# A decoder layer on eight cores: the first norm's rows of six groups loaded transposed and scaled in place

**Trace summary.** How to read it: one execution, slowest core, us unless ns; L and a number is a source line. 1 busy time by engine, 2 the same in 40 slices (tenths; PEclk the granted TensorE clock), 3 DMA queues, 4 the chain that set the end, 5 groups by cost and what they waited for, 6 DMA issues and landing times.

```text
span 2152.8 us, 39548 instructions; the slowest of 8 cores (2131.9 to 2152.8 us)
## 1 busy us (share of the span) xinstructions
PE 2022.6 (94%) x12448; PEld 1008.5 (47%) x12448; DVE 1102.6 (51%) x2167; ACT 970.3 (45%) x2101; POOL 146.9 (7%) x247
## 2 busy tenths in 40 slices
PE   3778999999999999999999999999999999999898
PEld 1334445544555445554455445454455444554443
DVE  4266445563555635556466536555355644455434
ACT  2444354344645455553443345443654436544312
POOL 2000000000000000000000000000000000000000
PEclk8998999999999999999999999999999999999999
DMA  9978759994577632336244633346233543234342
GB/s 206 198 133 217 167 117 188 189 239 158 141 196 187 207 134 93 127 128 216 108 147 154 222 125 110 127 143 211 99 137 129 179 156 124 103 118 148 130 146 116
DMA packets 90192, 332.13 MB, mean 154 GB/s; under 512 B 7480, under 2 KB 47816, under 8 KB 61328
## 3 DMA queue, kind: packets, MB, share of 16 engines
q0 software_dynamic: 70480, 243.62, 41.6%
q1 hardware_dynamic: 19520, 85.98, 11.7%
HBM read 322.32 MB, written 50.33 MB: 173 GB/s over the span
## 4 chain that ended last, share of the span: by engine, by line
PE 77%; DMA 8%; DVE 6%; ACT 5%; issue 5%; ACTq 0%; DVEq 0%; SPq 0%; POOLq 0%
PE pbank L943 20%; PE pbank L935 18%; PE pbank L763 8%; PE pbank L899 5%; PE pbank L801 5%; PE pbank L909 4%; PE pbank L767 3%; PE pbank L927 3%; PE pbank L812 3%; DMA sb_wsl<-w_in 2%; PE pbank L757 2%; DMA sb_wsl<-w_out 2%; DMA wcopy<-sb_VA 1%; DMA sb_wsl<-w_xkv 1%; DMA wcopy<-sb_wsl 1%
## 5 line engine op out<-in xcount | busy, mean ns | idle before, releaser
L1014 ACT ACTIVATE sb_PT<-pbank 128x512 bf16<-128x512 f32 (+3 forms) x640 | 327.9, 532 | 435.8 <-DVE pbank L1191 323.3
L935 PE MATMUL pbank<-sb_hAC,sb_wsl 128*128 128x512 bf16 (+2 forms) x2112 | 455.9, 362 | 4.3 <-DVE sb_hAC L1137 2.1
L943 PE MATMUL pbank<-sb_wsl,sb_big 128*128 128x512 bf16 x1152 | 269.1, 380 | 7.7 <-DVE sb_big L1296 7.6
L935 PEld LDWEIGHTS pbank<-sb_hAC,sb_wsl 128*128 128x128 bf16 x2112 | 187.3, 98 | 186.5 <-issue 23.0
L1284 DVE SCALAR_TENSOR_TENSOR sb_x<-pbank,sb_stat,sb_x 128x512 f32<-128x512 f32 x256 | 191.2, 749 | 162.2 <-PE pbank L943 161.6
L1296 DVE TENSOR_TENSOR sb_big<-sb_rtmp 128x512 bf16<-128x512 bf16 x256 | 108.9, 425 | 318.1 <-ACT sb_rtmp L1082 317.5
L1082 ACT ACTIVATE sb_rtmp<-pbank 128x512 bf16<-128x512 f32 x256 | 152.2, 596 | 193.3 <-PE pbank L935 190.8
L801 PE MATMUL pbank<-sb_QTx,sb_KTx 73*128 73x512 bf16 (+3 forms) x640 | 219.6, 352 | 2.0 <-DVE sb_S_f L1235 0.9
L943 PE MATMUL pbank<-sb_kmT,sb_big 128*128 128x512 bf16 x896 | 207.2, 379 | 0.0
L763 PE MATMUL pbank<-sb_hAC,sb_wsl 128*128 128x512 bf16 x800 | 195.7, 403 | 5.7 <-DMA sb_wsl<-w_in 3.3
L812 PEld LDWEIGHTS pbank<-sb_VA,sb_PT 128*128 128x128 bf16 x2176 | 143.2, 98 | 105.7 <-issue 17.3
(11 more groups left out here) (166 smaller groups left out, 2239.5 us busy)
## 6 DMA issues: line engine op xcount, KB each, us to landing
sb_wsl<-wcopy POOLq DMA_DIRECT2D x146, 1024.0 KB, 5.9
sb_kmT<-wcopy POOLq DMA_DIRECT2D x45, 1024.0 KB, 5.7
wcopy<-sb_wsl SPq DMA_DIRECT2D x19, 1024.0 KB, 9.7
out<-sb_x SPq DMA_DIRECT2D x32, 512.0 KB, 7.1
sb_x<-x SPq DMA_DIRECT2D x28, 512.0 KB, 9.0
sb_xt<-x SPq DMA_DIRECT2D x27, 512.0 KB, 5.9
sb_wsl<-w_up POOLq DMA_DIRECT2D x12, 1024.0 KB, 17.3
sb_kmT<-w_down POOLq DMA_DIRECT2D x8, 1024.0 KB, 15.7
```

Source lines behind the costliest of these rows:

```text
L935: i = e.matmul(bank[:, c0:c1], wk[:, k, cb * 128:(cb + 1) * 128], hAC[:, HC, k, c0:c1], start=k == 0, stop=k == 7)
L943: i = e.matmul(bank[:, :], big[:, k, tsl], wk[:, k, :], start=k == 0, stop=k == 7)
L1014: e.activation(PT[:, j.n % 4, j.c:512], bank[:, j.c:512], AF.Exp).then_inc(S["ex.act"], 1)
```

**Old kernel.**

| | us |
|---|---|
| median of 3 runs (2142.1 to 2147.8) | 2142.78 |
| the profiled execution's own time | 2154.39 |
| its span on the slowest core (2131.9 to 2152.8 over cores) | 2152.8 |
| TensorE busy, slowest core | 2022.6 (94%) |
| VectorE busy | 1102.6 (51%) |
| ScalarE busy | 970.3 (45%) |
| moved by DMA | 332.13 MB, mean 154 GB/s |

**Task.**

```python
def rms_norm(x, g):
    xf = x.astype(jnp.float32)
    y = xf * lax.rsqrt(jnp.mean(xf * xf, axis=-1, keepdims=True) + EPS)
    return (y * g.astype(jnp.float32)).astype(x.dtype)
...
        h = rms_norm(x, norm_mix[l])
        proj = h @ w_in[l]
        qa, ka, va, qg, kg, vg, glr, rg = jnp.split(proj, offsets, axis=-1)
        o_a = moba_attention(...)          # block-sparse attention, 8 heads
        o_g = gla_chunked(...)             # gated linear attention, 4 heads
        o_g = rms_norm(o_g, g_norm[l]).reshape(B, T, G_WIDTH) * jax.nn.silu(rg)
        x = x + jnp.concatenate([o_a, o_g], axis=-1) @ w_out[l]
        h = rms_norm(x, norm_xattn[l])
        ...                                # cross-attention, 4 heads, 256 memory tokens
        h = rms_norm(x, norm_mlp[l])
        x = x + jnp.square(jax.nn.relu(h @ w_up[l])) @ w_down[l]
    return rms_norm(x, norm_final)
```

**Change tried.** For groups 3 to 8, a DMA on GpSimd's queue loads the group's 512 rows transposed from a second input `xT` (the same values, transposed on the host), converting float32 to bf16, straight into `hAC[:, HA]`, issued after the slab load that waits for group i's last gate projection. The untransposed rows are still loaded tile by tile into `xt`, where ScalarE squares and sums them (`xq`); one logarithm and one exponential serve all four tiles (`xr`). The 512 reciprocal roots are written to memory and read back as a broadcast to 128 partitions (`rbc`). VectorE scales the eight feature slices in place by gain and root (`xh`), two after each of four steps of the filler's last tile. The filler loses its two waiting steps for each tile. Groups 1 and 2, and the other norms, stay.

```diff
--- before.py
+++ after.py
@@ -69,9 +69,10 @@
         self.known = {}
         self.uses = {}
         self.tile_use = {}
-        self.x_last = 0
+        self.x_first = self.x_last = 0
         self.mlp_norm = [0] * TT
         self.late = []
+        self.rest_end = {}
 
     def n_of(self, kind):
         return self.count.get(kind, 0)
@@ -195,7 +196,7 @@
             j.at = 16 * (loads + 1)
             j.xn = last
             P.tile_use[buf] = (loads + 1, j.n + 1)
-            P.x_last = P.tile_use.get("xt", (0, 0))[1]
+            P.x_first, P.x_last = P.tile_use.get("xt", (0, 0))
         return j
 
     def norm2(gain, dst, t):
@@ -255,6 +256,7 @@
         w = P.slab("w_in", 2576)
         for cb in range(4):
             P.add("rp", bank=P.pool(), frees=("rp.act",), w=w, c=cb, **a)
+        P.rest_end[w] = i
 
     def attention(i):
 
@@ -322,6 +324,11 @@
         def sums(t):
             P.add("gb", bank=P.pool(), frees=("gb.act",), **a[t])
 
+        def scaled(n):
+            if norms:
+                for k in range(2 * n, 2 * n + 2):
+                    P.add("xh", s=(i + 1) // NG, g=(i + 1) % NG, c=k)
+
         gates(0)
         yield False
         sums(0)
@@ -329,6 +336,10 @@
         for t in range(4):
             P.add("gq", **a[t])
             yield False
+            if norms:
+                P.add("xq", s=(i + 1) // NG, g=(i + 1) % NG, t=t)
+                if t == 3:
+                    P.add("xr", s=(i + 1) // NG, g=(i + 1) % NG)
             yield False
             P.add("gk", bank=P.pool(), frees=("gk.act",), **a[t])
             P.add("gc", bank=P.pool(), frees=("gc.dve",), **a[t])
@@ -337,30 +348,33 @@
                 gates(t + 1)
             P.add("ge", bank=P.pool(), frees=("ge.dve",), **a[t])
             yield False
+            if t == 3:
+                scaled(0)
             j = P.add("gd", bank=P.pool(), **a[t])
             ob = j.b
             yield False
+            if t == 3:
+                scaled(1)
             if t < 3:
                 sums(t + 1)
             P.add("gr", **a[t])
             P.add("gs", **a[t])
             yield False
+            if t == 3:
+                scaled(2)
             P.add("gn", b=ob, **a[t])
             P.release(ob, ("gn.dve", P.n_of("gn")))
             yield False
             P.add("gf", bank=P.pool(), frees=("gf.dve",), **a[t])
-            if norms:
-                norm1("x", (i + 1) // NG, (i + 1) % NG, t)
-                yield True
-                yield True
-                norm2(0, HA, t)
+            if t == 3:
+                scaled(3)
             yield False
 
     def filler(i):
         norms = 0 < i < ngrp - 1
         if i >= ngrp:
             return Filler(iter(()), 0, iter(()), 0, totals.get(i))
-        return Filler(attention(i), 8 * (4 * (i % NG) + 4) + 3, linear(i, norms), 2 + 4 * (10 if norms else 8), totals.get(i))
+        return Filler(attention(i), 8 * (4 * (i % NG) + 4) + 3, linear(i, norms), 2 + 4 * 8, totals.get(i))
 
     def memory_products(slot, between):
 
@@ -585,7 +599,7 @@
             project_rest(i, between, (lambda: f.slot(1, 0)) if ci < 0 else (lambda: f.slot(0.5, 0)))
         if i == ngrp - 1:
             for t in range(3):
-                P.add("xpre", t=t, at=P.x_last)
+                P.add("xpre", t=t)
         if ci < 0:
             def next_norm(k):
                 if k % 2 == 1 and k < 8:
...
+    xT_d = dt("xT", [nseq, D, T])
...
+    rs_d = dt("rs", [G], kind="Internal")
...
+        rbc = sb("rbc", [128, G], F32)
+        xst = sb("xst", [128, 12], F32)
...
@@ -757,7 +775,9 @@
                         i = e.transpose(pbh[j.b][:, k * 128:(k + 1) * 128], xn[:, j.n % 2, k * 128:(k + 1) * 128], ident_b[:])
                     i.then_inc(S["norm2.pe"], 1)
                 elif j.kind in ("qp", "kp", "gp", "rp"):
-                    if j.kind == "qp":
+                    if j.kind == "qp" and gi >= 2:
+                        e.wait_ge(S["xh.dve"], 8 * (gi - 1))
+                    elif j.kind == "qp":
                         e.wait_ge(S["norm2.dve"], j.xn)
                     for k in range(8):
                         i = e.matmul(bank[:, :], wk[:, k, j.c * 128:(j.c + 1) * 128], hAC[:, HA, k, :], start=k == 0, stop=k == 7)
@@ -1039,6 +1059,16 @@
                     e.activation(gs[:, 4:8], gs[:, 0:4], AF.Ln, bias=EPS, scale=1.0 / 128).then_inc(S["gln.act"], 1)
                     e.wait_ge(S["gln.act"], j.n + 1)
                     e.activation(gs[:, 8:12], gs[:, 4:8], AF.Exp, scale=-0.5).then_inc(S["gr.act"], 1)
+                elif j.kind == "xq":
+                    e.wait_ge(S["xt"], 16 * (P.x_first + j.n + 1))
+                    if j.t == 0 and gi > 2:
+                        e.wait_ge(S["rsw"], 16 * (gi - 2))
+                    e.activation(xt[:, :], xt[:, :], AF.Square, accum_out=xst[:, j.t:j.t + 1]).then_inc(S["xq.act"], 1)
+                elif j.kind == "xr":
+                    e.wait_ge(S["xq.act"], 4 * (j.n + 1))
+                    e.activation(xst[:, 4:8], xst[:, 0:4], AF.Ln, bias=EPS, scale=1.0 / D).then_inc(S["xln.x"], 1)
+                    e.wait_ge(S["xln.x"], j.n + 1)
+                    e.activation(xst[:, 8:12], xst[:, 4:8], AF.Exp, scale=-0.5).then_inc(S["xr.act"], 1)
                 elif j.kind == "gs":
                     e.wait_ge(S["ge.dve"], j.n + 1)
                     e.copy(S_b[:, :, :], S_f[:, :, :]).then_inc(S["gs.act"], 1)
@@ -1132,6 +1162,12 @@
                         if j.src == "first" and j.n >= 2:
                             e.wait_ge(S["norm2.pe"], j.n - 1)
                         e.tensor_scalar(xn[:, j.n % 2, :], src, stat[:, sl + 2:sl + 3], None, ALU.mult).then_inc(S["xn.dve"], 1)
+                elif j.kind == "xh":
+                    if j.c == 0:
+                        e.wait_ge(S["xraw"], 16 * (gi - 1))
+                        e.wait_ge(S["rsb"], 16 * (gi - 1))
+                    e.scalar_tensor_tensor(hAC[:, HA, j.c, :], hAC[:, HA, j.c, :], gains[0][:, j.c:j.c + 1], rbc[:, :],
+                                           ALU.mult, ALU.mult).then_inc(S["xh.dve"], 1)
                 elif j.kind == "norm2":
                     e.wait_ge(S["norm2.pe"], j.n + 1)
                     e.tensor_tensor(hAC[:, j.dst, :, j.col:j.col + 128], pbh[j.b].rearrange("p (a b) -> p a b", b=128),
@@ -1337,11 +1373,25 @@
                     e.wait_ge(S["vw.dve"], 8 * j.c + 4 * (j.s + 1))
                     e.dma_start(out=wcopy_d[P.known["vw", (j.s, j.c)]],
                                 in_=keep_vw[j.c, j.s]).then_inc(S[("keepA", "keepB", "keepD", "keepA")[2 * j.c + j.s]], 16)
+                elif j.kind == "xq":
+                    if j.n == 0:
+                        e.wait_ge(S["xn.dve"], P.x_last)
+                    else:
+                        e.wait_ge(S["xq.act"], j.n)
+                    t0 = j.g * G + j.t * 128
+                    e.dma_start(out=xt[:, :], in_=x_d[j.s, t0:t0 + 128, :]).then_inc(S["xt"], 16)
+                elif j.kind == "xr":
+                    e.wait_ge(S["xr.act"], j.n + 1)
+                    e.dma_start(out=rs_d.rearrange("(t p) -> p t", p=128), in_=xst[:, 8:12]).then_inc(S["rsw"], 16)
+                    e.wait_ge(S["rsw"], 16 * (j.n + 1))
+                    if j.n:
+                        e.wait_ge(S["xh.dve"], 8 * j.n)
+                    e.dma_start(out=rbc[:, :], in_=rs_d.unsqueeze(0).to_broadcast([128, G])).then_inc(S["rsb"], 16)
                 elif j.kind == "xpre":
                     if j.t < 2:
                         e.wait_ge(S["rp.pe"], 4 * NG * nseq)
                     elif j.t == 2:
-                        e.wait_ge(S["xn.dve"], j.at)
+                        e.wait_ge(S["xq.act"], 4 * (NG * nseq - 2))
                     else:
                         e.wait_ge(S["gq.dve"], 4 * NG * nseq)
                     t0 = T - G + j.t * 128
@@ -1388,6 +1438,12 @@
                 if name == "w_xqT":
                     dst = dst.rearrange("p a b -> p (a b)").rearrange("p (k d) -> p k d", d=D)
                 e.dma_start(out=dst, in_=src).then_inc(S["w%d" % slot], 16)
+                if 0 < P.rest_end.get(last, 0) < NG * nseq - 1:
+                    nx = P.rest_end[last] + 1
+                    e.wait_ge(S["rp.pe"], 4 * nx)
+                    c0 = nx % NG * G
+                    e.dma_start(out=hAC[:, HA], in_=xT_d[nx // NG].rearrange("(k p) t -> p k t", p=128)[:, :, c0:c0 + G]
+                                ).then_inc(S["xraw"], 16)
 
         with nc.allow_non_contiguous_dma(reason="strided weight / constant loads"):
             with nc.Block() as block:
@@ -1487,6 +1543,7 @@
     for c in range(NCORES):
         m = dict(shared)
         m["x"] = np.ascontiguousarray(x[c * nseq:(c + 1) * nseq])
+        m["xT"] = np.ascontiguousarray(x[c * nseq:(c + 1) * nseq].transpose(0, 2, 1))
         m["mem"] = np.ascontiguousarray(mem[c * nseq:(c + 1) * nseq])
         in_maps.append(m)
```

(4 more changed lines are left out.)

**Forecast.** TensorE, busy for 94% of the span, was taken to bound the kernel where the change acts; 2142.8 less 15.2 us of transposes and 2 us of waits gave about 2126 us, range 2113 to 2146.

**After the run.** The kernel now needs 6.6% more time.

The change made the kernel slower. The changed kernel takes 2289.24 us (median of 5 runs, 2285.05 to 2291.76) against 2147.8 us for the kernel before beside it; the ratio is 1.0659, 95% interval 1.0636 to 1.0682, or about 141 us. The profiled execution's spans over the cores are 2280.1 to 2284.6 us, and the granted TensorE clock is 0.951 to 0.955.

A forecast was written before the change was run, and what follows sets the result against it.

The forecast's parts named there:

- 15.2 us of transposes: TensorE, first norm of groups 3 to 8: 192 of 800 transposes go, taking 15.2 of their 63.3 us busy.
- 2 us of its waits: TensorE's waits for normalized rows, 6.1 us in the stretch shared with the other norms: 2 us taken to go.
- the roots' trip through memory: Two small transfers before the first scaling, given several filler steps of lead, about 15 us by estimate.
- The strongest way to a slower kernel: Converting loads delay slabs or a late broadcast stalls VectorE: 8 us in six groups, about 2174 us; slower by over 0.3%: 0.14.
- The gain of 17 us: Whole kernel: 15.2 and 2 us off 2142.8 us, to about 2126 us; chance of faster by over 0.3% was 0.72.
- VectorE's balance: VectorE loses 24 evictions and 24 scalings, 47 us, and gains 48 scalings, 29 us; that relief lies off the path.
- 0.6 us: VectorE's new 128x512 scalings: time taken for each, between 425 ns (all-bf16 product) and 749 ns (fused, PSUM operand).
- the transposes' price: TensorE: 63.3 us busy for 800 transposes, so 15.2 us for the 192 removed.
- the converting loads hidden: Six transposed 2 MB loads, issued a whole stage before use; converting weight loads take 16 to 28 us; expected hidden.
- the evictions' fall from 100 to 76: VectorE loses 24 evictions of 1217 ns, with the 24 of 100 tiles no longer transposed.
- the lead that the trip was given: Several filler steps before the first scaling, about 15 us, estimated from the stage's length.

**Why the prediction was wrong.**

The prediction was 2126 us, faster, by removing 15.2 us of transposes from TensorE and 2 us of its waits. The time rose by about 141 us, to 2289.24 us.

**The step that failed: that the roots' trip through memory would be hidden by a lead of several filler steps, about 15 us.** The sum had no term for the trip. The lead was about right: in the one group followed closely, whose store was issued at 991.18 us, VectorE came to its first scaling 12.6 us after the store was issued. The trip took 33.5 us: 21.6 us until the store of the 512 reciprocal roots had landed, and 11.8 us for the broadcast. The prediction called the two transfers small; they are, at 2 KB and 256 KB, by their bytes. But the store is 512 pieces of 4 bytes.

**The main cause, shown: the store of the 512 roots in pieces of 4 bytes.** It takes 20.6 to 28.0 us in the six groups on the slowest core, and while it runs the DMA engines are 93 to 98% busy in four of the six and move 11 to 14 GB/s there. (In the second group they are 33% busy, and the store takes 24.5 us all the same: the busy share is not what makes it slow.) About half of that time goes with the neighbouring core's store: in the last four groups one core of a pair took 10.1 to 13.6 us for its store and the other 19.6 to 23.3 us, in 15 of 16 pairs; and in the two cases followed closely the slabs and the broadcast of the earlier core hardly moved until the later store had landed. With the store in 128 pieces of 16 bytes, the dependences and order the same, it landed in 1.7 us in the group followed closely, and the kernel took 2168.37 us, ratio 1.0136, so 112 of the 141 us hang on the form of the store.

The loss has two main parts. With both transfers made but no one waiting for them, the kernel took 2185.84 us; without them, 2148.69 us. So 38 us come from the transfers themselves. Slab copies near a store landed in some 20 us and more in place of some 6 us; but with nobody waiting for the roots TensorE waited long for a slab in the first of the six groups alone, 16.0 us, and how much of the rest goes back to the slabs is not shown. The broadcast's share of the 38 us was not measured apart either; with the 16-byte store, the broadcast, the waits that are left and slower scalings together cost 19 us over the kernel without the trip. The other 93 us come with the scalings' wait for the broadcast: VectorE works in order, stands 104.4 us in all, and the squared activations behind it come late, for which TensorE waits 61.9 us where it waited 6.6 us (15.6 us with the transfers made and nobody waiting). The remaining 10 us are there without the trip too. Part of this is paid twice: after its waits TensorE is granted a lower clock, 0.60 in the 14 us after one trip, and 0.951 to 0.955 over the whole kernel against 0.983 to 0.986 without the trip.

**The strongest way to a slower kernel was named, and its size was wrong.** The prediction had the late broadcast stalling VectorE, or the converting loads holding up slabs, at 8 us in each of six groups and 2174 us in all. The first came true: VectorE stood 5.7 to 22.4 us for the broadcast in each group, and the kernel lost 141 us, 23.5 us a group. The thing that held up the slabs was the store of the roots, not the converting loads: these landed in 13.6 us, and when they were left out as well the kernel without the trip took 2144.83 us, ratio 1.0018, in place of 2148.69 us, ratio 1.0045, intervals overlapping.

**The gain of 17 us would not have come either.** The transposes did fall, by 14.4 us of busy time. Without the trip the kernel still took 2148.69 us, ratio 1.0045, about 10 us more than before. The prediction set VectorE's balance (47 us off, 29 us on) off the path; VectorE is 51% busy. Its 48 scalings took 746 ns each, not 0.6 us, so 36 us; and they stand in the last quarter of each group's filler, two at a time, where the evictions and scalings of the kernel before were spread over the whole stage. With the scalings left out as well the kernel took 2134.19 us, ratio 0.9968. So about 16 us were lost to them, although VectorE has less to do in all than before. In TensorE's waits 5.7 us of this show, as the wait for the squares (14.1 us with the scalings, 8.4 us without); the rest was not traced, and whether it is their bunching was not tried. The 10 us of the 17 that are missing even then may lie in the loads or in the filler spread anew over 34 steps in place of 42; that was not settled.

**Right:** the transposes' price, the converting loads hidden or nearly so, the evictions' fall from 100 to 76, and the lead that the trip was given.

**What to carry to other kernels.**

Price a small transfer by its pieces, not its bytes, and ask what runs on the same DMA engines, and on the neighbouring core, meanwhile: a 2 KB store one element at a time held up megabytes of weights. Work that is moved to an engine half idle still costs where that engine works in order and something on the path stands behind it; put an instruction that waits for a transfer only where its data have long landed. Spreading it as finely as the work that it replaces may help too; no run here tried it. After a change that lets TensorE wait, read the granted clock too, since the wait is followed by slower matmuls.

**What the runs showed of the hardware.**

The 4-byte store's time is not in proportion to its pieces. In the last four groups 128 pieces of 16 bytes took 1.5 to 3.1 us on all eight cores, and 512 pieces of 4 bytes, on the core of a pair whose store was over first, 10.1 to 13.6 us. Whether the pieces' size, their order in memory or their number decides it stays open.

The neighbouring core is held up as well, it seems. Where the broadcast was not waited for, the profiled core's store in the third group took 9.1 us, and its neighbour's was under way for 10 us more, until 980.5 us; all that time the profiled core's slabs moved at about 19 GB/s, and its broadcast took 19.9 us. That the two cores of a pair share what such a store occupies would fit; no run had one core store alone.

While the 4-byte stores run, engines also stood with nothing in the profile to wait for. In the changed kernel TensorE stood so ahead of the matmuls of the up projection five times, 16.8 us in all. In the group whose store was issued at 991.18 us it stood 4.40 us ahead of the last of eight matmuls, between which the program has no wait; it went on at 1011.66 us, and ScalarE, idle for 8.77 us, at 1012.05 us, both within about a microsecond of the store's landing at 1012.6 us. On the neighbouring core, whose own store had landed by 1000.6 us, ScalarE stood 9.61 us, until 1012.21 us. With the transfers made but not waited for there were three such waits of TensorE, 9.5 us; two of them, 2.93 and 5.45 us, came after the core's own store had landed and ended at 979.79 and 1722.44 us, as the neighbour's landed (980.5 and 1722.5 us). Without the trip none is listed ahead of these matmuls, and with the 16-byte store they come to 0.4 us. That the 4-byte store holds up the engines' instructions or semaphores would fit, but no run showed it.

A scaling of 128x512 in place took 746 ns with its broadcast operand (float32) read in order and 1127 ns with that operand read in steps of 16 bytes.
